# Two inner norms of an encoder layer: normalised tiles made in two sweeps of 320 tokens

### What is the reference?

```python
x = x + 0.5 * gt1 * swiglu(modulate(rms_norm(x, norm_ffn1), sh1, sc1), ...)      # width 2816
m, new_state = hybrid_mixer(modulate(rms_norm(x, norm_mix), sh2, sc2), past, w_in, w_out, ...)
x = x + gt2 * m
x = x + 0.5 * gt3 * swiglu(modulate(rms_norm(x, norm_ffn2), sh3, sc3), ...)
# modulate(z, sh, sc) = z * (1 + sc) + sh; the norms of the mixer and of the second
# swiglu are the "inner norms"; h is their result, [640 tokens, 1024]
```

### What does the change do?

Both inner norms make h in two sweeps. The first makes columns 320 to 639 of all 8 tiles, the second columns 0 to 319; a tile's second-sweep steps need no GpSimd. rstd is copied from PSUM to SBUF first. Between the sweeps VectorE scales the three ahead products. TensorE takes the second-half products unit by unit and not tile by tile. `mix_act`, `mix_dve` and `mix_pool` begin when the second sweep has ended. In the second feed-forward the readings of units 0 and 1 are put into the second sweep, ahead of its tile 5 on ScalarE and of tile 6 on VectorE.

```diff
+        def act_rstd(act, n):
+            act.wait_ge(rstd_done, 2 * n - 1)
+            act.activation(rstd_sb(n), bank[2][:, P:4 * P], ACT.Copy).then_inc(xh_hi_done, 1)
...
+        def rstd_times_back(dve, n, out, m, first):
+            if first:
                 dve.wait_ge(rstd_done, 2 * n)
+            dve.tensor_tensor(out[:, 3 * P:], x_t[:, m, 3 * P:], bank[3][:, 0:2 * P], ALU.mult)
+            if first:
+                dve.wait_ge(xh_hi_done, ahead_hi_at(n) + KD + 2)
+            dve.tensor_tensor(out[:, HALF:3 * P], x_t[:, m, HALF:3 * P], rstd_sb(n)[:, HALF:], ALU.mult).then_inc(t_done, 1)
+
+        def rstd_times_front(dve, n, out, m, j):
+            if j >= 2:
+                dve.wait_ge(xh_hi_done, front_h_at(n, j - 2))
+            dve.tensor_tensor(out[:, 0:HALF], x_t[:, m, 0:HALF], rstd_sb(n)[:, 0:HALF], ALU.mult).then_inc(xh_lo_done, 1)
+
+        def ahead_rows(dve, n, banks, out):
+            for i in range(3):
+                dve.wait_ge(xh_used, XH0 + 3 * (n - 1) + i + 1)
+                dve.tensor_copy(shift_col[:, i:i + 1], banks(i)[:, HALF:HALF + 1])
+                dve.tensor_tensor(out(i), banks(i)[:, 0:HALF], rstd_sb(n)[:, 0:HALF], ALU.mult).then_inc(xh_lo_done, 1)
...
 (act_modulate: second halves as before, then)
+            for m in range(KD):
+                act.wait_ge(xh_lo_done, front_t_at(n, m))
+                if m >= 2:
+                    act.wait_ge(xh_lo_done, front_lo_at(n, m - 2))
+                act.activation(h32[:, m % 2, 0:HALF], t1[:, m % 2, 0:HALF], ACT.Identity,
+                               scale=amp[:, n, m, 0:1], bias=mod[:, 3 * n * KD + m, 0:1]).then_inc(xh_hi_done, 1)
+                act.wait_ge(xh_hi_done, front_h_at(n, m))
+                act.activation(h_hi[:, m, 0:HALF], h32[:, m % 2, 0:HALF], ACT.Copy).then_inc(xh_hi_done, 1)
...
 (dve_modulate, second halves, then)
+            lo_back(KD - 1)
+            ahead_rows(dve, n, lambda i: ahead_banks(i)[0], ahead_out)
+            for m in range(KD):
+                rstd_times_front(dve, n, t1[:, m % 2], m, m)
+                if m >= 1:
+                    lo_front(m - 1)
+            lo_front(KD - 1)
...
 (act_modulate_halves and dve_modulate_halves: the same two sweeps, with)
+                    if i_ == 5:
+                        gate_out(act, 0)
...
+                    if i_ == 6:
+                        first_up_out(dve)
...
         def mix_act(act):
             act.wait_ge(h_lo_done, T_LO + 2 * KD)
+            act.wait_ge(xh_lo_done, front_lo_at(1, KD - 1))
...
-            def project(u, i, x_parts, n=KD, width=P):
+            def project(u, i, x_parts, n=KD, width=P, front=False):
                 start_unit(u)
                 for k in range(n):
+                    if front:
+                        pe.wait_ge(xh_lo_done, front_lo_at(1, k))
...
 (project_three; the same in pe_halves)
-                for k in range(KD - 2):
-                    pe.wait_ge(h_lo_done, T_LO + KD + k + 1)
-                    for i in range(3):
-                        product(i, k, 1)
                 for i in range(3):
-                    for k in (KD - 2, KD - 1):
-                        pe.wait_ge(h_lo_done, T_LO + KD + k + 1)
+                    for k in range(KD):
+                        if i == 0:
+                            pe.wait_ge(h_lo_done, T_LO + KD + k + 1)
                         mm = product(i, k, 1)
                     mm.then_inc(unit_done, 1)
```

More of the change, by code:

```diff
@@ L388, in act_square, with ahead_hi_at, ahead_lo_at, front_h_at @@
             act.activation(sq_of[n][:, m % 2, at:TOK], x_t[:, m, at:TOK], ACT.Square).then_inc(sq_done, 1)
-        def ahead_at(n):
-            return XH0 + (KD + 4) * (n - 1)
+        def ahead_hi_at(n):
+            return XH0 + (1 + KD + 1 + 2 * KD) * (n - 1)
+        def ahead_lo_at(n):
+            return XH0 + (1 + KD + 3 + 2 * KD) * (n - 1)
+        def front_h_at(n, j):
+            return ahead_hi_at(n) + KD + 2 + 2 * j + 1
+        def front_hi_at(n, j):
+            return ahead_hi_at(n) + KD + 2 + 2 * j + 2
+        def front_t_at(n, j):
+            return ahead_lo_at(n) + KD + 4 + max(1, 2 * j)
+        def front_lo_at(n, j):
+            return ahead_lo_at(n) + KD + 4 + min(2 * j + 3, 2 * KD)
+        def rstd_sb(n):
+            return std_of[n][:, 0:3 * P]
         def ahead_of(n, part, m):
@@ L409, in shift_lo @@
         def shift_lo(dve, n):
-            dve.wait_ge(xh_hi_done, ahead_at(n) + 1)
+            dve.wait_ge(xh_hi_done, ahead_hi_at(n) + 1)
             if n == 1:
@@ L423, in ahead_lo @@
         def ahead_lo(dve, n, m):
-            dve.wait_ge(xh_hi_done, ahead_at(n) + m + 2)
+            dve.wait_ge(xh_hi_done, ahead_hi_at(n) + m + 2)
             dve.scalar_tensor_tensor(out=ahead_of(n, 1, m)[:, 0:HALF], in0=x_t[:, m, 0:HALF], scalar=amp[:, n, m, 0:1],
@@ L434, in act_std @@
             act.wait_ge(ss_done, KD + 2 * n)
[L435 to L443, removed]
+            act.activation(ss_tok[:, 1], bank[2][:, 0:NT], ACT.Sqrt, scale=1.0 / D, bias=EPS).then_inc(std_done, 3)
+        def act_rstd(act, n):
+            act.wait_ge(rstd_done, 2 * n - 1)
+            act.activation(rstd_sb(n), bank[2][:, P:4 * P], ACT.Copy).then_inc(xh_hi_done, 1)
         def add_last_square(dve, n):
@@ L454, in norm_rstd @@
             dve.wait_ge(std_done, 4 * n)
[L455 to L461, removed]
-                dve.wait_ge(rstd_done, 2 * n)
[L463 to L466, removed]
+            dve.reciprocal(ss_tok[:, 0], ss_tok[:, 1]).then_inc(r_tok, 3)
+        def rstd_times_back(dve, n, out, m, first):
+            if first:
+                dve.wait_ge(rstd_done, 2 * n)
+            dve.tensor_tensor(out[:, 3 * P:], x_t[:, m, 3 * P:], bank[3][:, 0:2 * P], ALU.mult)
[11 more added lines that the diff above has]
+                dve.tensor_tensor(out(i), banks(i)[:, 0:HALF], rstd_sb(n)[:, 0:HALF], ALU.mult).then_inc(xh_lo_done, 1)
         def pool_square_sums(pool, n):
@@ L481, in act_modulate @@
             n = 1
+            act_rstd(act, n)
             act.wait_ge(tables_done, tables_at(n) + 2)
@@ L484, in act_modulate @@
                 g = n * KD + m
-                if m == 0:
-                    first_half(act, n, m, h32[:, g % 2, 0:HALF], t1[:, g % 2, 0:HALF], h_hi[:, m, 0:HALF])
-                at = 0 if m else HALF
                 act.wait_ge(t_done, g + 1)
@@ L491, in act_modulate @@
                     act.wait_ge(h_hi_done, T_HI + g - 1)
-                act.activation(h32[:, g % 2, at:SEQ], t1[:, g % 2, at:SEQ], ACT.Identity,
+                act.activation(h32[:, g % 2, HALF:SEQ], t1[:, g % 2, HALF:SEQ], ACT.Identity,
                                scale=amp[:, n, m, 0:1], bias=mod[:, 3 * n * KD + m, 0:1]).then_inc(hp_done, 1)
@@ L495, in act_modulate @@
                 act.wait_ge(hs_done, g + 1)
-                act.activation(h_hi[:, m, at:TOK], h32[:, g % 2, at:TOK], ACT.Copy).then_inc(h_hi_done, 1)
-            act.wait_ge(xh_used, XH0 + 3)
-            for i in range(3):
-                act.activation(shift_col[:, i:i + 1], ahead_banks(i)[0][:, HALF:HALF + 1], ACT.Copy)
-                act.activation(ahead_out(i), ahead_banks(i)[0][:, 0:HALF], ACT.Copy).then_inc(xh_hi_done, 1)
+                act.activation(h_hi[:, m, HALF:], h32[:, g % 2, HALF:], ACT.Copy).then_inc(h_hi_done, 1)
+            for m in range(KD):
[6 more added lines that the diff above has]
+                act.activation(h_hi[:, m, 0:HALF], h32[:, m % 2, 0:HALF], ACT.Copy).then_inc(xh_hi_done, 1)
         def dve_modulate(dve):
@@ L507, in dve_modulate, with lo_back, lo_front @@
             split_lo(dve, U_IN + AHEAD)
-            def lo(m):
+            def lo_back(m):
                 g = n * KD + m
[L511 to L515, removed]
                 dve.wait_ge(h_hi_done, T_HI + g + 1)
-                dve.tensor_tensor(h_lo[:, m, at:TOK], h32[:, g % 2, at:TOK], h_hi[:, m, at:TOK].bitcast(F32),
+                dve.tensor_tensor(h_lo[:, m, HALF:], h32[:, g % 2, HALF:], h_hi[:, m, HALF:].bitcast(F32),
                                   ALU.subtract).then_inc(h_lo_done, 1)
+            def lo_front(m):
+                dve.wait_ge(xh_hi_done, front_hi_at(n, m))
+                dve.tensor_tensor(h_lo[:, m, 0:HALF], h32[:, m % 2, 0:HALF], h_hi[:, m, 0:HALF].bitcast(F32),
+                                  ALU.subtract).then_inc(xh_lo_done, 1)
             for m in range(KD):
@@ L523, in dve_modulate @@
                 dve.wait_ge(hs_part, g - 1)
-                rstd_times(dve, n, t1[:, g % 2], m, halves=m == 0)
+                rstd_times_back(dve, n, t1[:, g % 2], m, m == 0)
                 if m >= 1:
[L526 to L530, removed]
+                    lo_back(m - 1)
+            lo_back(KD - 1)
[5 more added lines that the diff above has]
+            lo_front(KD - 1)
         def pool_modulate(pool):
@@ L917, in first_half_of, with halves_of, gate_out, first_up_out @@
```

(104 more changed lines are left out.)

### Where does the old version spend its time?

One profiled execution on the slowest core, in us unless ns is written; L12 is line 12 of the kernel. 1 busy time (PEld: TensorE's weight loads), 2 busy tenths in 40 slices (PEclk: granted clock), 3 DMA queues, 4 the chain that ended last, 5 costly groups with the idle time before them and its releaser, 6 DMA issues. The chain is left out here.

```text
span 1430.7 us, 28728 instructions
## 1 busy us (share of the span) xinstructions
PE 1387.1 (97%) x11591; PEld 1303.0 (91%) x11591; DVE 909.6 (64%) x1679; ACT 575.7 (40%) x1159; POOL 394.8 (28%) x353
## 2 busy tenths in 40 slices
PE   5999999999999999999999999899999999999998
PEld 4999999999999999999897677799999999999997
DVE  5546764576477672477958885656766368744864
ACT  5432431342243462654326435435442134413444
POOL 1602421330242251432002221024630235203500
PEclk9999999999999999999999999999999999999999
DMA  9634444445343324331206022241224123331231
GB/s 344 177 123 145 133 163 148 148 151 174 120 146 115 103 55 108 86 74 45 74 23 150 17 80 69 60 133 45 60 60 133 47 64 91 110 90 50 72 102 74
DMA packets 207945, 148.77 MB, mean 104 GB/s; under 512 B 21195, under 2 KB 191468, under 8 KB 207816
## 3 DMA queue, kind: packets, MB, share of 16 engines
q1 hardware_dynamic: 204648, 137.54, 32.3%
q0 software_dynamic: 3168, 9.42, 2.4%
HBM read 139.99 MB, written 6.95 MB: 103 GB/s over the span
## 5 line engine op out<-in xcount | busy, mean ns | idle before, releaser
L1281 PE MATMUL pair<-b_hi,w_hi 128*128 128x320 f32 x720 | 224.3, 311 | 0.0
L1281 PE MATMUL pair<-b_hi,w_lo 128*128 128x320 f32 x720 | 222.5, 309 | 0.0
L1281 PE MATMUL pair<-b_lo,w_hi 128*128 128x320 f32 x720 | 222.4, 309 | 0.0
L1415 PE MATMUL pair<-act_hi,w_hi 128*128 128x320 f32 x656 | 150.8, 311 | 0.0
L1415 PE MATMUL pair<-act_lo,w_hi 128*128 128x320 f32 x656 | 149.4, 309 | 0.0
L1415 PE MATMUL pair<-act_hi,w_lo 128*128 128x320 f32 x656 | 149.4, 309 | 0.0
L627 DVE SCALAR_TENSOR_TENSOR x_t<-pair,gate,x_t 128x320 f32<-128x320 f32 x120 | 52.5, 479 | 148.2 <-PE pair L1415 125.3
L739 ACT ACTIVATE w_hi<-sums_a 128x512 fp32r<-128x512 f32 x72 | 45.1, 627 | 246.4 <-POOL sums_a L773 129.3
L1281 PEld LDWEIGHTS pair<-b_hi,w_hi 128*128 128x128 f32 x720 | 135.1, 188 | 7.0 <-issue 4.5
L1148 DVE TENSOR_TENSOR uvw<-pair,uvw 128x320 f32<-128x320 f32 (+1 forms) x126 | 67.6, 537 | 115.5 <-PE pair L1281 115.4
L1281 PEld LDWEIGHTS pair<-b_lo,w_hi 128*128 128x128 f32 x720 | 135.2, 188 | 0.0
(11 more groups left out here) (554 smaller groups left out, 3264.5 us busy)
## 6 DMA issues: line engine op xcount, KB each, us to landing
w_mod_raw<-w_mod SPq DMA_DIRECT2D x28, 1024.0 KB, 6.3
w_raw<-ffn_w_gate SPq DMA_DIRECT2D x40, 512.0 KB, 4.0
raw_more<-ffn_w_up SPq DMA_DIRECT2D x40, 512.0 KB, 3.9
w_raw<-w_in SPq DMA_DIRECT2D x22, 512.0 KB, 3.8
w_raw<-ffn_w_down SPq DMA_DIRECT2D x16, 384.0 KB, 3.5
raw_more<-ffn_w_down SPq DMA_DIRECT2D x16, 384.0 KB, 3.6
w_mod_a<-w_mod SPq DMA_DIRECT2D x4, 1024.0 KB, 10.7
w_mod_b<-w_mod SPq DMA_DIRECT2D x4, 1024.0 KB, 11.2
```

Source lines behind the costliest of these rows:

```text
L1281: mm = pe.matmul(job_bank(j, BANK_OF[part]), w[:, at, kk], mv[:, kk, s], start=(kk == 0 and v == 0 and part in FIRST_OF_BANK), stop=(kk == ...
L1415: mm = pe.matmul(pair[part % 2][:, b, 0:HALF], w[:, slot, k], mv[:, k, b * HALF:(b + 1) * HALF], start=(k == 0 and v == 0), stop=(k == n - ...
```

### How fast was the old version?

| | before |
|---|---|
| median of 3 runs | 1432.05 us (1430.72 to 1432.55) |
| profiled execution | 1432.47 us, span 1430.7 us |
| PE busy | 1387.1 us (97%) |
| DVE, ACT, POOL busy | 909.6, 575.7, 394.8 us (64, 40, 28%) |

### What did the forecast say?

TensorE, at 97% of the span, was taken to bound the kernel through the late start of each stage's fourth unit; 7.5 us in the mixer plus 2 in the second feed-forward gave 1441.5 us, range 1436.5 to 1447.

### What happened to the run time?

Change in run time: +0.86%.

| | before | after |
|---|---|---|
| median of 6 runs | 1431.45 us (1430.72 to 1432.55) | 1444.36 us (1442.42 to 1444.95) |
| profiled execution | 1432.47 us, span 1430.7 us | 1444.41 us, span 1442.6 us |
| PE busy | 1387.1 us | 1393.6 us |
| DVE, ACT, POOL busy | 909.6, 575.7, 394.8 us | 915.2, 581.9, 392.5 us |

The ratio is 1.0086, with a 95% interval of 1.0076 to 1.0097, and the medians differ by 12.9 us. TensorE has the same 11591 matmuls, yet its busy time grew by 6.5 us. The rest of the 11.9 us between the two spans, 5.4 us, is idle time.

What follows compares the result with a forecast made beforehand.

Steps and rivals of the forecast that it cites:

- The release in the mixer: Mixer's norm: ScalarE frees PSUM pair 1 at 539 to 540 us against 531.2, 7.5 us taken as the delay.
- the row sums: Mixer's norm: per-tile step times from the profile rows, added up, put the release of pair 1 8 us later.
- a better overlap: Mixer's norm: if the sweeps overlap better, pair 1 comes free 5.5 us later and not 8.
- The sweeps: Mixer's norm: second-half sweep at 1.5 us a tile, first-half sweep at 1.2, ending at about 538 us.
- The low clock: Behind a gap of some 6 us TensorE may also lose granted clock; covered only by the range's upper end.
- The second feed-forward: Second feed-forward: the reading of unit 1 ends at about 1008 us and not 1005.9, 2 us later.
- The first sweep and the three rows: Second feed-forward: first sweep ends near 998 us, the three scaled rows near 999.5.
- Nothing behind these points waits enough to take it up: Behind both delayed points: no later wait absorbs the delays, so 7.5 plus 2 us count in full.

### Why was the prediction right, and too small?

**What happened.** The change made the kernel 12.9 us slower. TensorE works in units of 128 output columns. The second unit of a stage lies in PSUM pair 1, a pair of banks, until ScalarE (in the mixer) or VectorE (in the second feed-forward) has read it, and the fourth unit writes the same pair next. The main cause is that the fourth unit behind each inner norm waits for this reading, which the change puts behind or late in the second sweep of tiles. Counted from the last square ahead of either norm, the fourth units start 5.8 and 2.2 us later than before (30.6 for 24.8 us, 29.4 for 27.2), behind waits of 3.7 and 4.2 us, where before there were 0.3 us each; and behind each gap the clock is at 1.2 GHz, which costs 1.6 and 2.2 us more. With 1.4 us of a slower start and 1.2 us given back by a key load this makes 12.0 us, of the 11.9 us between the profiled executions. With only the mixer's reading moved into the second sweep its fourth unit started at 25.2 us, 5.4 us sooner, and the kernel took 1439.72 us (ratio 1.0058 and not 1.0086). The reading alone does not give the whole back: other work that stands behind the second sweep then holds TensorE, as told below.

**The release in the mixer: the cause right, the size partly by luck.** The forecast was that pair 1 comes free 8 us later by the row sums, 7.5 taken: second copy ending at 539 to 540 us. It ended at 538.3, in an execution that was 1.4 us behind by then. TensorE began its fourth unit 5.8 us later than before, which is near the 5.5 that the forecast gave for a better overlap. The stage cost 7.4 us only because the low clock behind the gap added 1.6, which the sum did not have. The sweeps were faster than forecast: 1.4 and 1.06 us a tile, not 1.5 and 1.2, and the gap was 3.7 us and not some 6.

**The low clock: named, but left out of the sum.** The forecast put it in the upper end of its range. It belonged in the sum, with 3.8 us in all: the gaps of 3.7 and 4.2 us, one of 2.9 us that was left when only the mixer's reading was moved, and one of 3.0 us when GpSimd's sums were put late were each followed by a granted clock of 0.50, and the first two cost 1.6 and 2.2 us so. The Trainium skill, page TensorE: Matmul & The Clock Gate, names the same two levels, 1.2 and 2.4 GHz (section What's actually happening), and tells of matmuls that start cold behind a wait for a load (section HAM oscillation — how this bites in real kernels); the trace agrees, 0.50 from 540 to 542 us behind a wait of 3.7 us, here for a release.

**The second feed-forward: the delay right, its price too small.** The forecast was that the reading of unit 1 ends at 1008 us, 2 us later than before; the stage cost 4.4 us. VectorE's reading ended at 1015.65, on an execution 7.5 us later: 2.3 us late in net terms, about what was forecast, and the low clock added the other 2.2. The size of the delay came out right by luck, for two misses cancelled. The first sweep and the three rows ended 1.8 us earlier than forecast. But the stretch from there to the reading took 10.4 us and not 8.5, for VectorE's steps beside GpSimd's sums took 1.14 to 1.17 us and not 0.49. One reason is in the change, as far as the trace tells; it was not tested alone. The multiply by the norm's factor read it from PSUM before and reads it from SBUF now, and only steps with both inputs in SBUF grew: beside the same sums, the product of PSUM pair 1 with a row in SBUF stayed at 0.48 us. The subtractions for the low parts, with both inputs in SBUF, were slow beside the sums before the change too, three in 2.98 us. The Trainium skill, page SBUF — State Buffer, section Terms, says that VectorE and GpSimd share a port pair that one of them holds for a whole instruction; the longer steps of this trace fit that. With the sums put behind the sweep the steps were 0.49 us again, and the sums then held up TensorE by 3.0 us at the first product that uses them.

**"Nothing behind these points waits enough to take it up": nearly right.** The stretch between the norms gave back 1.2 us, from a wait for a key load that was 1.6 us before and 0.5 after.

**What was not the cause.** The unit-by-unit order of the second-half products has waits of its own (1.2 us at either norm), but with the old order alone the kernel took 1444.19 us: the wait for the release grew from 3.7 to 7.5 us. In the changed kernel the clock also read 0.50 from 526 to 528 us, behind such a wait, and that too was hidden ahead of the release. Once the release is early, this is no longer hidden. With the mixer's reading and GpSimd's loads moved, the clock fell in the same way and the fourth unit started at 26.7 us; with the reading alone moved it did not fall, and the unit started at 25.2; with the old order as well it started at 24.6. Nor does the length of the two sweeps make the mixer's fourth unit late, since 24.6 us is no later than the 24.8 before. In the second feed-forward the second sweep does bind once the release is early: with the two readings two tiles earlier the fourth unit started 2.0 us sooner than before the change, but then it and the fifth unit waited 3.0 us in all for late tiles and for the reading of unit 2.

**What the release hid.** The two sweeps do not bring the time of before with an early release either. In the mixer five small loads of GpSimd, also behind the second sweep, held TensorE for 2.9 us once the release was early. With both moved, the stage took 43.5 us, against 41.3 before and 48.7 in the changed kernel. So the program order behind the sweep explains 5.2 of its 7.4 us. Of the other 2.2 us, 1.9 lay ahead of the fourth unit, which started at 26.7 us and not at 24.8, its three forerunners having run in part at the low clock; the remaining 0.3 us were not taken apart. In the second feed-forward two tiles' earlier reading gained 2.5 of 4.4 us.

**What stays open.** With the loads moved, and in the two kernels that combined the edits, TensorE waited 1.5 to 1.7 us for a key load in attention and went on at a lower clock; the stretch between the norms took 2.6 to 2.9 us more than in the changed kernel. The wait goes with the load's own landing: the slowest key load took 4.3 to 4.5 us in these three kernels and in the one before, and 3.5 to 3.9 us in the four with waits of 0.3 to 0.5 us. What makes the landing longer is open. So no kernel that was run came near the time of before; the best took 1439.72 us. The end times show the release in the mixer as a cause. For the release in the second feed-forward (1441.67 us, an interval that overlaps that of the changed kernel) and for the loads only the trace does.

### What carries over to other kernels?

When a pass is split so that its first half serves the waiting engine sooner, list what stands behind the second half in each engine's program: buffer releases, loads, weight splits. Each of them moves back by the whole second half. And price a gap of several microseconds on TensorE with the low clock that follows it, here about half as much again (1.6 us behind 3.7, 2.2 behind 4.2).

Taking one gate away shows the next one: here the release, then five small loads, then ScalarE's steps on the third unit (1.0 us). Follow one stage between fixed instructions of the trace, since the end time mixes the gain with waits elsewhere.

### What did the runs show of the hardware?

- Whether the clock falls behind a short gap was not the same from run to run. A wait of 1.6 us for a key load left it at 1.00 (before the change); a wait of 1.7 us at the same place brought 0.66 over the next 5 us. A wait of 1.2 us for the last second-half tile of the first norm was followed by 0.50 in the changed kernel, and by 1.00 at the same place when only the readings of the second feed-forward were moved.
- VectorE's steps with two SBUF inputs, 320 columns of fp32, took 0.48 to 0.49 us alone and 1.14 to 1.17 us beside GpSimd's sums; with one input in PSUM 0.48 us in both cases.
- The start, before anything that differs, took 506.6 to 508.4 us; between 20 and 40 us the granted clock read 0.66 to 1.00 in stretches of 10 us.
- Eight key loads of 256 KB each took 2.9 to 4.5 us from issue to landing; the slowest of the eight took 3.5 us in one kernel and 4.5 in another.
